# The two ends of an eight-core decoder trunk: activations handed over with features as rows, against tokens as rows with transposes on the chip

## The chip, the cores and the metric

The kernel runs on all 8 cores of one Trainium2 chip, each core on its own share of the batch and without talking to the others. The metric is the device time in microseconds of the slowest core, from one launch. The layout of the inputs and outputs in HBM is the host's affair: a host-side transpose of `x` and of `y` lies outside the metric, in the kernel before (where there is none) and in the changed one alike.

## The reference, cut to what matters

The reference is one inference step of a two-layer decoder trunk on a prompt group (8 sequences of 2048 tokens) and a sample group (128 sequences of 4 tokens), with 1024 features a token. Only the ends matter here: what goes in first and what comes out last.

```python
def _trunk(x, pos, s5_re, s5_im, ret, hg, conv, p):
    ...
    for layer in range(DEPTH):
        h = _rmsnorm(x, p['norm_mix'][layer])
        ...
        x = x + y.astype(x.dtype)          # S5 + retention mixer, or HGRN2 mixer
        h = _rmsnorm(x, p['norm_ffn'][layer])
        y, buf = _conv_ffn(h, conv[layer], ...)
        x = x + y.astype(x.dtype)
    x = _rmsnorm(x, p['norm_final'])
    return x, ...

def _rmsnorm(x, w):
    xf = x.astype(F32)
    y = xf * lax.rsqrt(jnp.mean(xf * xf, axis=-1, keepdims=True) + NORM_EPS)
    return (y * w.astype(F32)).astype(x.dtype)
```

Each core takes one prompt sequence and 16 sample sequences (64 tokens), so its `x` is 2048 x 1024 and 64 x 1024 numbers in float32, and its `y` is as large.

## The kernel before

**Stages.** Each core works through its prompt in two segments of 1024 tokens; the 64 sample tokens ride along in the first. `_body` runs, for each segment: `load_x`, then layer 0 (`mixer_ab`, `ffn`), layer 1 (`mixer_c`, `ffn`), and `final`. The residual stream stays in on-chip memory the whole segment as `xT`, with features on the 128 partitions (8 blocks, `KT`) and tokens along the free axis. The tokens are cut into chunks: c0 and c1 of 512 prompt tokens, and in the first segment c2 with the 64 sample tokens.

**The start of a segment (`load_x`).** HBM holds `x` with tokens as rows, so each tile of 128 tokens is loaded to a staging buffer (`xst`, two of them, in the arena) with rows of 4 KB, turned by 8 float32 transposes on TensorE into two PSUM banks, and copied by two ScalarE copies to `xT`. Eight such tiles make a segment, and a ninth of 64 tokens in the first. A barrier ends it.

**The norm (`rmsnorm`).** For each chunk ScalarE squares 8 feature blocks, TensorE sums them over the features with 8 matmuls against a matrix of ones, ScalarE makes the reciprocal root with Ln and Exp, and VectorE scales the 8 blocks (`scalar_tensor_tensor`). There is one buffer of squares. The first `rmsnorm` of a segment is the first thing in `mixer_ab`; the weights of its projection (`w_in_ab`) come through four staging buffers and are cast by ScalarE behind the norm.

**The end of a segment (`final`).** The last `rmsnorm` writes `hF` in float32; each tile of 128 tokens is turned back by 8 transposes, copied out of PSUM to one of two buffers (`ost`), half by ScalarE and half by VectorE, and stored with rows of 4 KB. Then comes a barrier, on which every engine waits for all stores to have landed, and then the next segment.

**What sets the order.** Each engine runs its instructions in the order in which the program was written; `Sched` adds the semaphore waits from the tiles that an operation reads and writes. All DMAs are issued by one queue, SyncE's (SP), in that order: a DMA that waits holds back those behind it. `Sched.op` and `Sched.dma` record everything, so that in the profile nearly every instruction has line L173, and the waits L168 (for an engine) and L170 (for a DMA); the tile names tell the operations apart.

Of the kernel before, what the change touches and what calls it, by code (L numbers as in the profile page):

```python
# [8 lines left out]
AF = mybir.ActivationFunctionType  # L9
ALU = mybir.AluOpType  # L10

NCORES = 8
D = 1024
KT = 8
SEQ = 2048
NSEG = 2
SEGT = SEQ // NSEG
NSMP = 64
NSS = 16
# [260 lines left out]
class Prog:  # L280
# [86 lines left out]

    def _declare_dram(self):
        d = self.din
        self.xp = d("xp", [SEQ, D])  # L370
        self.xs = d("xs", [NSMP, D])
        self.consts_d = d("consts", [128, NCONST])
        self.wg_d = d("wg", [2, D, DFF])
        self.wu_d = d("wu", [2, D, DFF])
        self.wd_d = d("wd", [2, DFF, D])
        self.conv0_d = d("conv0", [2, 32, DFF])
        self.w_in_ab = d("w_in_ab", [D, 2560])
        self.glu_w = d("glu_w", [512, 512])
        self.w_out_ab = d("w_out_ab", [D, D])
        self.s5_sp = d("s5_sp", [128, 48])  # L380
        self.s5_BT = d("s5_BT", [2, 128, 2048])
        self.s5_CT = d("s5_CT", [2, 128, 2048])
        self.s5re0 = d("s5re0", [NSS, 2048])
        self.s5im0 = d("s5im0", [NSS, 2048])
        self.ret0 = d("ret0", [NSS, 4, 128, 128])
        self.pos_d = d("pos", [128, NSS], I32)
        self.cpos_d = d("cpos", [128, SEGT])
        self.w_in_c = d("w_in_c", [D, 4096])
        self.w_out_c = d("w_out_c", [D, D])
        self.hg0 = d("hg0", [NSS, 8, 128, 128])  # L390
        o = self.dout
        self.y_p = o("y_p", [SEQ, D])
        self.y_s = o("y_s", [NSMP, D])
        self.conv_p = o("conv_p", [2, 2, DFF])
        self.conv_s = o("conv_s", [2, 32, DFF])
        self.s5re_p = o("s5re_p", [16, 128])
        self.s5im_p = o("s5im_p", [16, 128])
        self.ret_p = o("ret_p", [4, 128, 128])
        self.s5re_s = o("s5re_s", [NSS, 2048])
        self.s5im_s = o("s5im_s", [NSS, 2048])  # L400
        self.ret_s = o("ret_s", [NSS, 4, 128, 128])
        self.hg_p = o("hg_p", [8, 128, 128])
        self.hg_s = o("hg_s", [NSS, 8, 128, 128])

    def _alloc(self, es):
        nc = self.nc
        sb = lambda name, shape, dt=F32: es.enter_context(nc.sbuf_tensor(name, shape, dt))
        self.consts = Tile("consts", sb("consts_sb", [128, NCONST])[:])
        self.xT = [Tile("xT%d" % c, None) for c in range(3)]
        xT_full = sb("xT", [128, KT, W0])  # L410
        self.xT_ap = xT_full
        self.identb = Tile("identb", sb("identb", [128, 128], BF16)[:])
        self.onesb = Tile("onesb", sb("onesb", [128, 128], BF16)[:])
        self.tails = Tile("tails", sb("tails", [128, 2, 2, FT])[:])
        self.Sret = Tile("Sret", sb("Sret", [128, 4, 128])[:])
        self.Sretb = Tile("Sretb", sb("Sretb", [128, 4, 128], BF16)[:])
        self.s5carry = Tile("s5carry", sb("s5carry", [128, 2, 16])[:])
        self.Shg = Tile("Shg", sb("Shg", [128, 8, 128])[:])
        self.Shgb = Tile("Shgb", sb("Shgb", [128, 8, 128], BF16)[:])
        arena_t = sb("arena", [128, ARENA_WORDS])  # L420
        self.arena = Arena(arena_t, ARENA_WORDS)
        self.ps = [Tile("ps%d" % i, es.enter_context(nc.psum_tensor("ps%d" % i, [128, 512], F32))[:]) for i in range(8)]
# [48 lines left out]
        return self.xT_ap[:, k0:k1, c0:c0 + n]  # L471

    def load_x(self, seg):
        ar = self.arena
        m = ar.mark()
        stg = Rot([ar.alloc("xst%d" % i, [D]) for i in range(2)])
        ident = self.C("ident")
        tiles = [(self.xp[seg * SEGT + t * 128: seg * SEGT + (t + 1) * 128, :], 128, t // 4, (t % 4) * 128) for t in range(8)]
        if seg == 0:
            tiles.append((self.xs[:, :], NSMP, 2, 0))  # L480
        banks = Rot([self.ps[6], self.ps[7]])
        for (src, rows, c, off) in tiles:
            st = stg.next()
            self.dma(st.ap[0:rows, :], src, writes=[st])
            for half in range(2):
                b = banks.next()
                for q in range(4):
                    k = half * 4 + q
                    self.tr(b.ap[:, q * 128:q * 128 + rows], st.ap[0:rows, k * 128:(k + 1) * 128], ident[0:rows, 0:rows],
                            [st, self.consts], [b])  # L490
                c0 = [0, 512, 1024][c] + off
                dst = self.xT_ap[:, half * 4:half * 4 + 4, c0:c0 + rows]
                srcv = b.ap.rearrange("p (q t) -> p q t", q=4)[:, :, 0:rows]
                self.cp("act", dst, srcv, [b], [self.xT[c]])
        self.sch.barrier()
        ar.release(m)

    def rmsnorm(self, seg, idx, out_tiles):
        sq, rs = self.sq, self.rs
        nwo = CL["nw"][0]  # L500
        eps_ap = self.C("eps")
        for (c, c0, n) in self.chunks(seg):
            s = sq.next()
            for k in range(KT):
                self.act(s.ap[:, k, 0:n], self.xcols(c, k, k + 1)[:, 0, :], AF.Square, [self.xT[c]], [s])
            b = self.ps[5]
            for k in range(KT):
                self.mm(b.ap[:, 0:n], self.onesb.ap, s.ap[:, k, 0:n], k == 0, k == KT - 1, [self.onesb, s], [b])
            r = rs.next()
            self.act(r.ap[:, 0:n], b.ap[:, 0:n], AF.Ln, [b], [r], bias=eps_ap, scale=1.0 / D)  # L510
            self.act(r.ap[:, 0:n], r.ap[:, 0:n], AF.Exp, [r], [r], scale=-0.5)
            for k in range(KT):
                self.stt(out_tiles[c].ap[:, k, 0:n], self.xcols(c, k, k + 1)[:, 0, :],
                         self.consts.ap[:, nwo + idx * 8 + k: nwo + idx * 8 + k + 1], r.ap[:, 0:n],
                         ALU.mult, ALU.mult, [self.xT[c], self.consts, r], [out_tiles[c]])

    def ffn(self, seg, layer):
        nc = self.nc
# [157 lines left out]
    def final(self, seg):  # L676
        ar = self.arena
        m0 = ar.mark()
        hF = [ar.alloc("hF%d" % c, [KT, 512 if c < 2 else NSMP]) for c in range(3)]
        self.rmsnorm(seg, 4, hF)  # L680
        osts = []
        for i in range(2):
            t_ = ar.alloc("ost%d" % i, [D])
            osts.append((t_, Tile("ostb%d" % i, t_.ap)))
        ost = Rot(osts)
        ident = self.C("ident")
        banks = Rot([self.ps[0], self.ps[1], self.ps[2], self.ps[3]])
        tiles = [(t // 4, (t % 4) * 128, 128, self.y_p[seg * SEGT + t * 128: seg * SEGT + (t + 1) * 128, :]) for t in range(8)]
        if seg == 0:
            tiles.append((2, 0, NSMP, self.y_s[:, :]))  # L690
        for (c, off, rows, dst) in tiles:
            oa, ob = ost.next()
            for half in range(2):
                b = banks.next()
                for q in range(4):
                    k = half * 4 + q
                    self.tr(b.ap[0:rows, q * 128:(q + 1) * 128], hF[c].ap[:, k, off:off + rows], ident, [hF[c], self.consts], [b])
                self.cp("act" if half == 0 else "dve", oa.ap[0:rows, half * 512:(half + 1) * 512], b.ap[0:rows, :], [b],
                        [oa] if half == 0 else [ob])
            self.dma(dst, oa.ap[0:rows, :], reads=[oa, ob])  # L700
        self.sch.barrier()
        ar.release(m0)

# [1055 lines left out]
```

How the kernel before makes its waits and increments, by code:

```python
        def run(eng):  # L162
            h = handles[eng]
            for fn, waits, s, dk in self.ops[eng]:
                for d in waits:
                    if d[0] == "e":
                        v = pe_rank[d[2]] if d[1] == "pe" else d[2]
                        h.wait_ge(sems[d[1]], v)
                    else:
                        h.wait_ge(dsems[d[1]], d[2])
                if fn is None:
                    continue
                ins = fn()
                if dk is not None:
                    ins.then_inc(dsems[dk], 16)
                elif eng == "pe":
                    if s in pe_rank:
                        ins.then_inc(sems[eng], 1)
                elif eng != "sp":
                    ins.then_inc(sems[eng], 1)
```

## Time and profile before

| | us |
|---|---|
| median of 3 runs | 3966.26 (3964.29 to 4041.65) |
| profiled execution: span of the slowest core (core 7); no time of its own is listed beside its span | 3946.4 |
| spans of the eight cores | 3914.3 to 3946.4 |
| median less this span: what lies around it | 19.9 |
| TensorE busy | 2344.3 (59%) |
| VectorE busy | 2087.2 (53%) |
| ScalarE busy | 1409.8 (36%) |
| mean granted TensorE clock, core 7 | 0.733 |

The span runs from the first to the last instruction of a core. Busy time is the time in which an engine executed; the rest it waited. No engine is busy throughout, so the shares say little of a stage by themselves: the ends of the segments are read in the timeline.

### The profile page before, as it was taken

To read this page: it belongs to the slowest core of one execution; us is meant where nothing else is said; L and a number is where in the kernel's file an instruction comes from. 1 tells how busy PE (TensorE), PEld (TensorE's weight loads), DVE (VectorE), ACT (ScalarE), POOL (GpSimd) and SP (SyncE) were. 2 spreads that over 40 slices of the span, in tenths; PEclk is the share of its full clock that TensorE was granted. 3 is DMA by queue.
4 is the path that set the end of the run, shared out by engine and by line. 5 is a ranking of instruction groups with operands and counts; after the bars stand their busy time and mean duration, and the time that the engine had idled before them with its cause. 6 is when DMAs were issued, how large, how long until landed. Compare 5 with 4: busy or idle time off the path is not lost.

```text
span 3946.4 us, 46501 instructions; the slowest of 8 cores (3914.3 to 3946.4 us)
## 1 busy us (share of the span) xinstructions
PE 2344.3 (59%) x13207; PEld 1266.9 (32%) x13207; DVE 2087.2 (53%) x3413; ACT 1409.8 (36%) x2486; POOL 853.0 (22%) x1712
## 2 busy tenths in 40 slices
PE   4555132324898676475897456132346987874996
PEld 2224021212344243362343323021222432442343
DVE  2232896922565645432665323796934656452655
ACT  4442101023643545303643344101016535453742
POOL 0001275720110021130210001175721100210210
PEclk9885555556999868557999688555568997666998
DMA  3535100002631625563630352100016418132641
GB/s 97 137 86 150 54 1 1 0 5 90 169 104 42 177 58 150 131 167 103 170 113 21 115 149 65 56 0 0 1 43 178 138 38 211 50 82 91 192 118 43
DMA packets 566113, 354.68 MB, mean 90 GB/s; under 512 B 94316, under 2 KB 538340, under 8 KB 565604
## 3 DMA queue, kind: packets, MB, share of 16 engines
q1 hardware_dynamic: 565860, 351.71, 32.3%
q8 instruction: 109, 1.79, 0.2%
q14 instruction: 144, 1.18, 0.1%
HBM read 328.60 MB, written 23.06 MB: 89 GB/s over the span
## 4 chain that ended last, share of the span: by engine, by line
PE 33%; DVE 20%; DMA 14%; ACT 12%; issue 9%; POOL 8%; SPq 3%; DVEq 1%; ACTq 0%; POOLq 0%
PE ps L173 33%; DVE arena L173 19%; ACT arena L173 11%; POOL arena L173 7%; DMA arena<-w_in_c 4%; SPq L173 3%; DMA arena<-wu 3%; DMA arena<-w_in_ab 2%; DMA arena<-hg 1%; ACT L173 1%; DMA arena<-xp 1%; DVE Shg L173 1%; DMA arena<-ret 1%; DMA arena<-w_out_ab 1%; DVEq L168 1%
## 5 line engine op out<-in xcount | busy, mean ns | idle before, releaser
L173 PE MATMUL ps<-arena 128*128 128x512 bf16 (+6 forms) x11512 | 2081.9, 340 | 1147.0 <-POOL arena L173 504.8
L173 PEld LDWEIGHTS ps<-arena 128*128 128x128 bf16 (+3 forms) x11512 | 1080.1, 117 | 2132.5 <-issue 1436.3
L173 POOL TENSOR_TENSOR arena<-arena 128x512 bf16<-128x512 f32 (+5 forms) x777 | 559.3, 737 | 664.3 <-DVE arena L173 553.5
L173 ACT CAST arena<-arena 128x1024 bf16<-128x1024 f32 (+3 forms) x472 | 450.7, 974 | 556.4 <-PE ps L173 149.4
L173 ACT COPY arena<-ps 128x2 f32<-128x2 f32 (+9 forms) x394 | 123.6, 316 | 1107.0 <-PE ps L173 1065.5
L173 DVE TENSOR_TENSOR arena<-arena 128x2 f32<-128x2 f32 (+9 forms) x701 | 402.9, 592 | 184.0 <-ACT arena L173 120.8
L173 DVE SCALAR_TENSOR_TENSOR arena<-ps,consts_sb,arena 128x511 f32<-128x511 f32 (+3 forms) x392 | 289.7, 739 | 249.5 <-ACT arena L173 230.1
L173 DVE TENSOR_TENSOR arena<-ps,arena 128x512 f32<-128x512 f32 (+2 forms) x409 | 257.8, 656 | 309.0 <-PE ps L173 201.4
L173 ACT ACTIVATE arena<-arena 128x512 f32<-128x512 f32 (+3 forms) x512 | 270.3, 544 | 331.3 <-DVE arena L173 281.4
L173 DVE TENSOR_TENSOR xT<-xT,ps 128x512 f32<-128x512 f32 (+1 forms) x400 | 236.1, 594 | 269.1 <-PE ps L173 247.3
L173 POOL COPY arena<-arena 128x2 f32<-128x2 f32 (+4 forms) x174 | 34.7, 200 | 1385.5 <-ACT arena L173 1385.5
L173 DVE SCALAR_TENSOR_TENSOR arena<-xT,consts_sb,arena 128x512 bf16<-128x512 f32 (+3 forms) x200 | 131.6, 658 | 300.2 <-ACT arena L173 281.1
L173 ACT ACTIVATE arena<-ps,consts_sb 128x512 f32<-128x512 f32 (+1 forms) x298 | 205.2, 693 | 97.1 <-PE ps L173 73.2
L173 PE MATMUL ps<-arena,onesb 128*128 128x512 bf16 (+1 forms) x233 | 93.3, 552 | 211.7 <-ACT arena L173 211.7
L173 DVE TENSOR_TENSOR arena<-arena,ps 128x512 bf16<-128x512 f32 (+2 forms) x268 | 163.1, 610 | 102.5 <-PE ps L173 95.8
L173 DVE TENSOR_TENSOR_SCAN arena<-arena 128x512 f32<-128x512 f32 (+1 forms) x168 | 200.8, 1195 | 19.0 <-ACT arena L173 5.0
L173 PE MATMUL ps<-identb,arena 128*64 128x128 bf16 (+1 forms) x664 | 79.1, 300 | 154.0 <-DVE arena L173 136.7
L173 DVE CAST arena<-arena 128x1024 bf16<-128x1024 f32 (+1 forms) x161 | 109.3, 705 | 80.2 <-DMA arena<-w_in_c 79.9
L173 POOL TENSOR_TENSOR arena<-arena,consts_sb 128x512 bf16<-128x512 bf16 (+2 forms) x33 | 35.0, 1062 | 526.6 <-DVE arena L173 245.8
L173 PE MATMUL ps<-consts_sb,arena 128*128 128x128 f32 (+6 forms) x474 | 82.9, 342 | 83.0 <-DMA arena<-xp 30.8
L173 ACT ACTIVATE arena<-ps 128x512 f32<-128x512 f32 (+5 forms) x197 | 84.5, 453 | 102.5 <-PE ps L173 97.6
L173 ACT ACTIVATE arena<-xT 128x512 bf16<-128x512 f32 (+1 forms) x200 | 110.7, 553 | 26.9 <-DMA conv_s<-arena 6.5
(51 smaller groups left out, 1115.1 us busy)
## 6 DMA issues: line engine op xcount, KB each, us to landing
arena<-w_in_c SPq DMA_DIRECT2D x160, 512.0 KB, 6.9
arena<-wg SPq DMA_DIRECT2D x88, 512.0 KB, 5.5
arena<-wu SPq DMA_DIRECT2D x88, 512.0 KB, 6.1
arena<-wd SPq DMA_DIRECT2D x88, 512.0 KB, 4.4
arena<-w_in_ab SPq DMA_DIRECT2D x64, 512.0 KB, 6.6
arena<-w_in_ab SPq DMA_DIRECT2D x80, 256.0 KB, 6.2
arena<-xp SPq DMA_DIRECT2D x16, 512.0 KB, 3.7
arena<-w_out_ab SPq DMA_DIRECT2D x16, 512.0 KB, 5.2
```

What stands on the lines that cost most here:

```text
L168: h.wait_ge(sems[d[1]], v)
L173: ins = fn()
```

## The change

`x` comes with features as rows (`xp` is 1024 x 2048, `xs` 1024 x 64), and `y` goes back so. `load_x` has two DMAs a chunk that write straight to `xT`, 4 feature blocks each (128 partitions x 4 blocks x 512 tokens: 512 rows of 2 KB, 1 MB; for c2, rows of 256 B). The transposes, the copies out of PSUM, the staging buffers and the barrier of `load_x` are gone. Since two DMAs fill a chunk, there are two names for it (`xT`, `xTb`), and `rmsnorm` waits for both. `final` stores `hF` straight to HBM, two DMAs a chunk, each behind the last scaling of its chunk. Nothing between the ends is touched. `kernel` transposes on the host.

```diff
-        self.xp = d("xp", [SEQ, D])
-        self.xs = d("xs", [NSMP, D])
+        self.xp = d("xp", [D, SEQ])
+        self.xs = d("xs", [D, NSMP])
...
     def load_x(self, seg):
-        ar = self.arena
-        m = ar.mark()
-        stg = Rot([ar.alloc("xst%d" % i, [D]) for i in range(2)])
...
-        for (src, rows, c, off) in tiles:
-            st = stg.next()
-            self.dma(st.ap[0:rows, :], src, writes=[st])
-            for half in range(2):
-                b = banks.next()
-                for q in range(4):
...
-                    self.tr(b.ap[:, q * 128:q * 128 + rows], st.ap[0:rows, k * 128:(k + 1) * 128], ident[0:rows, 0:rows],
-                            [st, self.consts], [b])
...
-                self.cp("act", dst, srcv, [b], [self.xT[c]])
-        self.sch.barrier()
-        ar.release(m)
+        for (c, c0, n) in self.chunks(seg):
+            src = self.xp[:, seg * SEGT + c0:seg * SEGT + c0 + n] if c < 2 else self.xs
+            for k0 in range(0, KT, 4):
+                self.dma(self.xcols(c, k0, k0 + 4), src[k0 * 128:(k0 + 4) * 128, :].rearrange("(k p) t -> p k t", p=128),
+                         writes=[self.xT[c]] if k0 == 0 else [self.xTb[c]])
...
     def rmsnorm(self, seg, idx, out_tiles):
-                self.act(s.ap[:, k, 0:n], self.xcols(c, k, k + 1)[:, 0, :], AF.Square, [self.xT[c]], [s])
+                self.act(s.ap[:, k, 0:n], self.xcols(c, k, k + 1)[:, 0, :], AF.Square, [self.xT[c], self.xTb[c]], [s])
...
     def final(self, seg):
         self.rmsnorm(seg, 4, hF)
...
-                    self.tr(b.ap[0:rows, q * 128:(q + 1) * 128], hF[c].ap[:, k, off:off + rows], ident, [hF[c], self.consts], [b])
-                self.cp("act" if half == 0 else "dve", oa.ap[0:rows, half * 512:(half + 1) * 512], b.ap[0:rows, :], [b],
-                        [oa] if half == 0 else [ob])
-            self.dma(dst, oa.ap[0:rows, :], reads=[oa, ob])
+        for (c, c0, n) in self.chunks(seg):
+            dst = self.y_p[:, seg * SEGT + c0:seg * SEGT + c0 + n] if c < 2 else self.y_s
+            for k0 in range(0, KT, 4):
+                self.dma(dst[k0 * 128:(k0 + 4) * 128, :].rearrange("(k p) t -> p k t", p=128), hF[c].ap[:, k0:k0 + 4, 0:n],
+                         reads=[hF[c]])
         self.sch.barrier()
         ar.release(m0)
```

How the instructions then stand, at three places. First the DMA queue (SP) at the start of the program; `consts` are the constants of all stages, `w_in_ab` the weights of the first projection:

```order
 L186 UNCONDITIONAL_BRANCH
 L173 DMA consts_sb<-consts 128x2325
-L173 DMA arena<-xp 128x1024 x8
-L173 DMA arena<-xs 64x1024
+L173 DMA xT<-xp 128x4x512 x4
+L173 DMA xT<-xs 128x4x64 x2
 L173 DMA arena<-w_in_ab 128x8x128 x4
 L173 DMA arena<-cpos 128x1024
```

The nine loads to staging buffers have become six loads to `xT`, in the same place behind the constants.

Next the same queue where the first segment ends and the second begins; `conv_s` is an output of the last ffn, `y_p` and `y_s` are the stores of the result:

```order
 L173 DMA arena<-wu 128x8x128
 L173 DMA conv_s<-arena 32x2816
-L173 DMA y_p<-arena 128x1024 x8
-L173 DMA y_s<-arena 64x1024
-L173 DMA arena<-xp 128x1024 x8
+L173 DMA y_p<-arena 128x4x512 x4
+L173 DMA y_s<-arena 128x4x64 x2
+L173 DMA xT<-xp 128x4x512 x4
 L173 DMA arena<-w_in_ab 128x8x128 x4
 L173 DMA arena<-cpos 128x1024
```

Seventeen DMAs have become ten, and the order of the tensors is the same.

Last ScalarE between the final norm of the first segment and the first norm of the second; the activations on `ps,consts_sb` and `arena` are the Ln and the Exp, those on `xT` the squares:

```order
 L173 ACTIVATE arena<-ps,consts_sb 128x64
 L173 ACTIVATE arena<-arena 128x64
-L173 COPY arena<-ps 128x512 x8
-L173 COPY arena<-ps 64x512
-L173 COPY xT<-ps 128x4x128 x16
 L173 ACTIVATE arena<-xT 128x512 x8
 L173 ACTIVATE arena<-ps,consts_sb 128x512
```

Twenty-five copies have gone from between the two norms, and the squares of the second segment come right behind the last Exp of the first.

## Rows read from the trace of the kernel before

**Rows 1.** The page's head: span and instructions of the slowest core.

```profile
span 3946.4 us, 46501 instructions; the slowest of 8 cores (3914.3 to 3946.4 us)
```

**Rows 2.** The page's chain that ended last, shares by engine.

```profile
PE 33%; DVE 20%; DMA 14%; ACT 12%; issue 9%; POOL 8%; SPq 3%; DVEq 1%; ACTq 0%; POOLq 0%
```

**Rows 3.** Timeline of the start: start us, us, engine, line, operation, tiles, [idle before].

```profile
1.06 0.39 SPq L173 DMA_DIRECT2D consts_sb<-consts  x1
1.51 25.36 SPq L173 DMA_DIRECT2D arena<-xp  x8
...
7.41 0.23 DVE L173 CAST identb<-consts_sb 128x128 bf16<-128x128 f32 x1 [7.41 <-DMA consts_sb<-consts]
...
10.64 1.28 ACT L173 ACT_TABLE_LOAD   x1 [10.64 <-PE ps L173]
...
34.76 5.67 ACT L173 ACTIVATE arena<-xT 128x512 bf16<-128x512 f32 x8
...
64.01 1.03 ACT L173 CAST arena<-arena 128x1024 bf16<-128x1024 f32 x1
```

**Rows 4.** Timeline of four weight loads in flight (512 KB each, rows of 2 KB).

```profile
91.99 64.36 SPq L173 DMA_DIRECT2D arena<-w_in_ab  x38
97.64 1.04 ACT L173 CAST arena<-arena 128x1024 bf16<-128x1024 f32 x1 [5.73 <-DMA arena<-w_in_ab]
...
102.86 1.04 ACT L173 CAST arena<-arena 128x1024 bf16<-128x1024 f32 x1 [0.82 <-DMA arena<-w_in_ab]
```

**Rows 5.** Timeline where the first segment ends and the second begins.

```profile
2161.72 6.74 DVE L173 SCALAR_TENSOR_TENSOR arena<-xT,consts_sb,arena 128x512 f32<-128x512 f32 x8 [18.76 <-ACT arena L173]
...
2172.91 6.74 DVE L173 SCALAR_TENSOR_TENSOR arena<-xT,consts_sb,arena 128x512 f32<-128x512 f32 x8 [4.46 <-ACT arena L173]
...
2180.51 3.01 DVE L173 SCALAR_TENSOR_TENSOR arena<-xT,consts_sb,arena 128x64 f32<-128x64 f32 x8 [0.86 <-ACT arena L173]
...
2184.20 14.24 SPq L173 DMA_DIRECT2D y_p<-arena  x8
...
2200.35 0.51 SPq L173 DMA_DIRECT2D y_s<-arena  x1
2203.36 21.30 SPq L173 DMA_DIRECT2D arena<-xp  x8
...
2231.51 5.68 ACT L173 ACTIVATE arena<-xT 128x512 bf16<-128x512 f32 x8
...
2252.91 1.03 ACT L173 CAST arena<-arena 128x1024 bf16<-128x1024 f32 x1
```

**Rows 6.** Issues of stores by line: KB each, median us from issue to landing.

```profile
y_p<-arena SPq DMA_DIRECT2D x16, 512.0 KB, 2.7
```

**Rows 7.** GB/s in 40 slices of 3890 to 3947 us (the stores at the end).

```profile
GB/s 0 11 0 0 0 0 16 0 0 0 0 0 0 0 0 0 0 0 0 0 0 0 0 0 0 0 0 0 0 356 379 172 388 175 362 374 181 397 164 0
```

**Rows 8.** DMA of 122 to 142 us, where loads of 256-B rows dominate.

```profile
DMA packets 11941, 4.08 MB, mean 204 GB/s; under 512 B 7851, under 2 KB 11939, under 8 KB 11939
```

**Rows 9.** Timeline of the program's end.

```profile
3923.24 6.74 DVE L173 SCALAR_TENSOR_TENSOR arena<-xT,consts_sb,arena 128x512 f32<-128x512 f32 x8 [4.11 <-ACT arena L173]
...
3930.67 12.24 SPq L173 DMA_DIRECT2D y_p<-arena  x8
```

**Rows 10.** Timeline of TensorE after the second segment's load: the norm's matmuls, then projections.

```profile
2237.33 3.57 PE L173 MATMUL ps<-arena,onesb 128*128 128x512 bf16 x8 [6.45 <-ACT arena L173]
...
2248.12 3.32 PE L173 MATMUL ps<-arena,onesb 128*128 128x512 bf16 x8 [7.22 <-ACT arena L173]
...
2254.09 3.23 PE L173 MATMUL ps<-arena 128*128 128x512 bf16 x8 [2.64 <-ACT arena L173]
...
2260.00 2.33 PE L173 MATMUL ps<-arena 128*128 128x512 bf16 x8 [2.68 <-DVE arena L173]
...
2264.10 5.59 PE L173 MATMUL ps<-arena 128*128 128x512 bf16 x16 [1.77 <-ACT arena L173]
```

**Rows 11.** Stretch 1320 to 1340 us, loads of `w_in_c`: busy of engines, clock, DMA share, GB/s.

```profile
1320.00:1340.00 20.00, 15.87 (x65) 6.42 (x64) 12.28 (x18) 11.35 (x21) 0.38 (x2) 0.91 0.95 244
```

More of the change, by code:

```diff
@@ L391, in _declare_dram @@
         o = self.dout
-        self.y_p = o("y_p", [SEQ, D])
-        self.y_s = o("y_s", [NSMP, D])
+        self.y_p = o("y_p", [D, SEQ])
+        self.y_s = o("y_s", [D, NSMP])
         self.conv_p = o("conv_p", [2, 2, DFF])
@@ L409, in _alloc @@
         self.xT = [Tile("xT%d" % c, None) for c in range(3)]
+        self.xTb = [Tile("xTb%d" % c, None) for c in range(3)]
         xT_full = sb("xT", [128, KT, W0])
@@ L473, in load_x @@
     def load_x(self, seg):
-        ar = self.arena
-        m = ar.mark()
-        stg = Rot([ar.alloc("xst%d" % i, [D]) for i in range(2)])
[L477 to L481, printed above, removed]
-        for (src, rows, c, off) in tiles:
-            st = stg.next()
-            self.dma(st.ap[0:rows, :], src, writes=[st])
-            for half in range(2):
-                b = banks.next()
-                for q in range(4):
-                    k = half * 4 + q
-                    self.tr(b.ap[:, q * 128:q * 128 + rows], st.ap[0:rows, k * 128:(k + 1) * 128], ident[0:rows, 0:rows],
-                            [st, self.consts], [b])
-                c0 = [0, 512, 1024][c] + off
-                dst = self.xT_ap[:, half * 4:half * 4 + 4, c0:c0 + rows]
-                srcv = b.ap.rearrange("p (q t) -> p q t", q=4)[:, :, 0:rows]
-                self.cp("act", dst, srcv, [b], [self.xT[c]])
-        self.sch.barrier()
-        ar.release(m)
+        for (c, c0, n) in self.chunks(seg):
[3 more added lines that the diff above has]
+                         writes=[self.xT[c]] if k0 == 0 else [self.xTb[c]])
     def rmsnorm(self, seg, idx, out_tiles):
@@ L514, in rmsnorm @@
                          self.consts.ap[:, nwo + idx * 8 + k: nwo + idx * 8 + k + 1], r.ap[:, 0:n],
-                         ALU.mult, ALU.mult, [self.xT[c], self.consts, r], [out_tiles[c]])
+                         ALU.mult, ALU.mult, [self.xT[c], self.xTb[c], self.consts, r], [out_tiles[c]])
     def ffn(self, seg, layer):
@@ L680, in final @@
         self.rmsnorm(seg, 4, hF)
[L681 to L696, printed above, removed]
-                    self.tr(b.ap[0:rows, q * 128:(q + 1) * 128], hF[c].ap[:, k, off:off + rows], ident, [hF[c], self.consts], [b])
-                self.cp("act" if half == 0 else "dve", oa.ap[0:rows, half * 512:(half + 1) * 512], b.ap[0:rows, :], [b],
-                        [oa] if half == 0 else [ob])
-            self.dma(dst, oa.ap[0:rows, :], reads=[oa, ob])
+        for (c, c0, n) in self.chunks(seg):
[3 more added lines that the diff above has]
+                         reads=[hF[c]])
         self.sch.barrier()
@@ L829 @@
         m = {
-            "xp": np.ascontiguousarray(inp["x_prompt"][b]),
-            "xs": np.ascontiguousarray(inp["x_sample"][NSS * b:NSS * (b + 1)].reshape(NSMP, D)),
+            "xp": np.ascontiguousarray(inp["x_prompt"][b].T),
+            "xs": np.ascontiguousarray(inp["x_sample"][NSS * b:NSS * (b + 1)].reshape(NSMP, D).T),
             "consts": consts,
@@ L848 @@
     B = _cores
-    y_p = np.stack([R[b]["y_p"] for b in range(B)])
-    y_s = np.concatenate([R[b]["y_s"].reshape(NSS, 4, D) for b in range(B)])
+    y_p = np.stack([R[b]["y_p"].T for b in range(B)])
+    y_s = np.concatenate([R[b]["y_s"].T.reshape(NSS, 4, D) for b in range(B)])
     conv_p = np.stack([R[b]["conv_p"] for b in range(B)], axis=1)
```

## The prediction

> **What bounds the kernel now.** I read the page's head and the chain that ended last, then the timeline at the four places that the change touches: two starts of a segment and two ends. The chain has no single owner: TensorE holds a third of it, VectorE a fifth, DMA 14% [rows 2] of a span of 3946.4 us [rows 1]. So an edit is worth what it takes off the chain at its own place, and nothing else. The edited places lie on the chain by construction, since nothing runs beside them: at the start no engine has other work until `x` is there, at the seam of the segments a barrier empties the chip, and at the end only the stores are left. What a place loses is therefore taken off the time one for one, until the next thing is late.
>
> **The start.** The reader is to see that the constants land at 7.41, that the eight loads are then issued in trickles until 26.9 (two staging buffers, each freed by transposes that wait for PSUM, which waits for ScalarE), and that the first square starts at 34.76 [rows 3]. After the change the queue holds the constants and then, without any wait, `x`. Chunk c0 is 2 MB, four times 512 KB. The nearest rows for rows of 2 KB are the four loads of `w_in_ab` that are issued together at 91.99: their casts start at 97.64 and 102.86, the first and the last of four, so 512 KB lands each 1.74 us (301 GB/s) once the stream runs, and 2 MB takes 10.9 us from the issue [rows 4]. Behind the constants the stream already runs: c0 lands at 7.41 + 4 x 1.74 = 14.4. ScalarE's table load of 1.28 us, which now waits behind a copy's operand, will wait behind `x` instead and stay on the path, so the first square starts at 14.4 + 0.1 + 1.3 = 15.8, against 34.76: **19.0 us**. Bounds: at the old trickle (eight loads in about 27 us, 3.4 each) c0 lands at 21.0, worth 12.4; at the rate of the stores at the end (up to 397 GB/s in a slice [rows 7], 1.32 us for 512 KB) at 12.7, worth 20.7. I take the loads' row, since it has the same direction and the same row length.
>
> What is late next: c1 must be there one chunk of the norm later. Chunks follow each other 11.2 us apart (VectorE's scaling starts at 2161.72 and 2172.91 [rows 5]), so c1 is wanted at 27.0, and lands at 14.4 + 7.0 = 21.4. The sample chunk and the weights come behind it in the queue; the first cast stands 29.3 us behind the first square (64.01 less 34.76), at 45, and 4.5 MB of `x` are through by 23. So nothing takes the place of the wait, and the DMAs are hidden by ScalarE's squares. The 72 transposes and 18 copies cost nothing more than this: they sat in the same interval.
>
> **The seam, stores.** The last scaling of c1 ends at 2172.91 + 6.74 = 2179.65 and that of c2 at 2180.51 + 3.01 = 2183.52; the stores, which have to pass through transposes, two copies and two buffers, are issued from 2184.20 on, and the last has landed when the queue moves on at 2203.36 [rows 5]. After the change c0's two stores leave at 2168.5 under the norm of c1. Those of c1 leave at 2179.7: a store of 512 KB lands 2.7 us after its issue [rows 6], and each 512 KB more takes 1.35 at some 390 GB/s [rows 7], so 2 MB land at 2179.7 + 2.7 + 3 x 1.35 = 2186.5. The 256 KB of `y_s` now have rows of 256 B, of which the trace has only loads: where they dominate, 204 GB/s [rows 8], hence 1.3 us more, 2187.8; with the queue's own steps I take 2188.0. Gain 2203.4 - 2188.0 = **15.4 us**. Bounds: best, c2's stores land 2.7 after their own issue, 2186.3, worth 17.1; worst, all stores at 204 GB/s and `y_s` at half that, 2179.7 + 2.7 + 3 x 2.57 + 2.6 = 2192.7, worth 10.7.
>
> The Trainium skill, page "DMA: Bandwidth & Descriptors", section "Specifications", has a rule against this part: transfers under 512 B do not reach line rate, since the DMA engine then reads, modifies and writes. The trace has 204 GB/s for short rows against 301 for those of 2 KB, which is a loss of a third and, for loads, no more; for stores no row here shows it. If `y_s` went at half the 204, the sum below would be 1.3 us smaller.
>
> **The seam, loads.** From the issue at 2203.36 to the first square at 2231.51 it takes 28.15 us now [rows 5]. After, 2 MB issued on an empty queue take 10.9 [rows 4] and the step to ScalarE 0.1, so 11.0; the table is the right one there, as it is now. Gain **17.2 us**. Bounds: at the old trickle 13.6 for c0, worth 14.4; at the stores' rate 2.7 + 3 x 1.35 = 6.8, worth 21.3. The queue behind it: the first cast comes 21.4 us after the first square (2252.91 less 2231.51), some 32 us after the issue; before it pass 4 MB of `x` (17.9 us) and four weight loads of 512 KB in rows of 512 B at 244 GB/s or more [rows 11], 8.6 us, together 26.5. That is hidden with 6 us to spare, the thinnest cover of the change.
>
> **TensorE's clock.** At the seam TensorE now does 136 transposes (72 at the end of the one segment, 64 at the start of the other) before the norm. The matmuls after them quicken: 8 take 3.57, 3.32, 3.23 and 2.33, then 16 take 5.59 [rows 10]. Without the transposes TensorE idles longer before them, and if all ran at the first pace the loss would be 0.25 + 0.34 + 1.24 + 1.55 = 3.4 us. The norm's matmuls, nearer to the rise, stay, so I charge **1.0 us** (bounds 0 and 3.4).
>
> **The end.** The last scaling ends at 3923.24 + 6.74 = 3929.98; the eight stores are issued from 3930.67 to 3942.91 [rows 9], the last landing near 3945.3, 1.1 before the span's end at 3946.4. After, only c1's two stores are left: 3930.0 + 0.1 + 6.75 = 3936.8, and 3937.9 with the 1.1: **8.5 us**. Bounds: at 204 GB/s 2.7 + 3 x 2.57 = 10.4, worth 4.9; at 397 GB/s 8.6.
>
> **The sum.** 19.0 + 15.4 + 17.2 + 8.5 - 1.0 = 59.1 us off the span of 3946.4, which makes 3887.3. The median of the runs is 19.9 us above this span; that lies around it and stays. Forecast: 3966.3 - 59.1 = 3907.2 us, 1.5% less. All worst bounds together give 12.4 + 10.7 + 14.4 + 4.9 - 3.4 = 39.0, so 3927; all best 20.7 + 17.1 + 21.3 + 8.6 = 67.7, so 3899.
>
> **Rivals.**
> *The loads of a chunk do not land in turn.* The queue may share its engines among all six loads, so that c0 is complete only when nearly all of `x` is. Then the start has 4.46 MB behind the constants: 7.41 + 14.8 + 1.4 = 23.6, worth 11.2; the seam loses the 7.0 us of c1. In all 59.1 - 7.8 - 7.0 = 44.3, so 3922. For it: of the four weight loads together in flight the first took 5.65 us (97.64 less 91.99), three times the step of the later ones. Against: the casts then follow evenly. Chance 0.10.
> *The new layout loads slowly (slower than before).* The rows of `x` lie 8 KB apart in HBM, a power of two, and all eight cores ask at once. If 4.2 MB come at a rate r, c1 sets the pace: the start ends 7.4 + 4.2/r + 1.4 after zero against 46.0 now, the seam 3.8 + 4.2/r after the issue against 39.4 now. That exceeds what the stores save (15.4 + 8.5, less 1.0 for the clock) from r = 87 GB/s downwards; at 75 GB/s the loss is 8.4/0.075 + 12.6 - 85.4 = 39 against 22.9 gained, so 3982. Against: `w_in_c` has rows of 512 B lying 16 KB apart and comes at 244 GB/s [rows 11]. Chance 0.02.
> The Trainium skill, page "DMA: Bandwidth & Descriptors", section "Latency and other measured facts", states that row pitches of large powers of two alias, 207 GB/s at 512 KiB down to 103 at 4 MiB; 8 KiB is not in its list. By its worst figure the loads would lose 8.7 us, and an estimate from it is 3952.
> *More than 2% faster.* That takes 79.3 us, 12 more than all best bounds; it would need a second effect, such as a clock granted earlier in the projections that follow. I see none in the rows: chance 0.06.
> *The change buys little,* because the weights are late at the seam: if `x` and the weights shared the queue so that the casts waited 10 to 20 us more, 40 to 50 would be left, about 3921. The 6 us of cover speak for it, the order of the queue against it. Chance 0.06.
>
> **How the numbers follow.** The forecast with its own bounds has 0.76. A measurement of this kernel can tell about 2% from no change, that is 79 us; the forecast and the two rivals at 3921 and 3922 all lie within it: same 0.92, faster 0.06, slower 0.02. The range goes from 3892, a little under the best bounds for the scatter of the runs, to 3932, over the worst bounds.
>
> **What would show it.** Right: first squares near 15.8 and, at the seam, some 30 us less between the scaling of c1 and the next segment's first square; landing of the 1 MB loads one after the other; first casts waiting for nothing. Wrong: squares of c1 that wait for a DMA, casts that wait for `w_in_ab` right after the norm, stores of `y_s` that hold the barrier past 2190, or a mean granted clock that differs from before's by more than a hundredth.

## The result, and the profile after

The changed kernel's five runs have a median of 3993.91 us (3897.49 to 4010.7), those of before, now also five, 4016.14 (3964.29 to 4041.65). In some executions of either kernel the cores of one die (in some, of both) run at a lower granted clock and take longer, which is why both medians lie far above the lowest runs, why the ratio is taken over the others, and why the profile below is not the one that came with the result but that of a second measurement of the same kernel (`e2_after_again`). The ratio is 0.9876, 95% interval 0.9839 to 0.9913: 1.2% less time, within the 2% that stands for no change.

The spans show the reason. First those of the profile that came with the result, by core and by die:

```profile
core 0: 3875.2 us, clock 0.731
...
core 7: 4005.3 us, clock 0.697
die 0 (median of its cores): 3891.1 us, clock 0.731
die 1 (median of its cores): 3970.7 us, clock 0.697
```

Then those of the second measurement:

```profile
core 2: 3884.4 us, clock 0.733
...
die 0 (median of its cores): 3875.0 us, clock 0.732
die 1 (median of its cores): 3873.8 us, clock 0.733
```

The execution that was profiled there took 3885.91 us, 1.5 more than its longest span. In that measurement the ratio is 0.9845 (0.9816 to 0.9873), and the median 3889.27 against 3954.34 of before.

The rows that answer to those of before are of core 2, the slowest of that second measurement. The start, to be read beside [rows 3]:

```profile
1.07 0.40 SPq L173 DMA_DIRECT2D consts_sb<-consts  x1
1.53 6.00 SPq L173 DMA_DIRECT2D xT<-xp  x4
...
16.62 1.28 ACT L173 ACT_TABLE_LOAD   x1 [16.62 <-DMA xT<-xp]
17.92 5.68 ACT L173 ACTIVATE arena<-xT 128x512 bf16<-128x512 f32 x8
28.72 5.66 ACT L173 ACTIVATE arena<-xT 128x512 bf16<-128x512 f32 x8
...
47.17 1.03 ACT L173 CAST arena<-arena 128x1024 bf16<-128x1024 f32 x1
```

The four loads go out within 6 us, the table load waits for `x`, and the squares of c1 follow those of c0 without a wait for a DMA; the first cast stands 29.3 us behind the first square, as before. The seam, beside [rows 5]:

```profile
2137.95 5.68 ACT L173 ACTIVATE arena<-xT 128x512 bf16<-128x512 f32 x8 [3.23 <-DMA conv_s<-arena]
...
2161.35 6.74 DVE L173 SCALAR_TENSOR_TENSOR arena<-xT,consts_sb,arena 128x512 f32<-128x512 f32 x8 [3.75 <-ACT arena L173]
2168.95 3.00 DVE L173 SCALAR_TENSOR_TENSOR arena<-xT,consts_sb,arena 128x64 f32<-128x64 f32 x8 [0.86 <-ACT arena L173]
...
2172.04 1.79 SPq L173 DMA_DIRECT2D y_s<-arena  x2
2177.94 2.29 SPq L173 DMA_DIRECT2D xT<-xp  x4
...
2186.49 5.68 ACT L173 ACTIVATE arena<-xT 128x512 bf16<-128x512 f32 x8 [17.64 <-DMA xT<-xp]
...
2207.64 1.03 ACT L173 CAST arena<-arena 128x1024 bf16<-128x1024 f32 x1
```

The queue goes on 5.9 us after `y_s` is issued; from there to the first square of the second segment it takes 8.55. The first cast is 21.2 us behind that square: no weight is late. The end, beside [rows 9], with the DMA of its last 40 us in 40 slices:

```profile
3870.06 6.74 DVE L173 SCALAR_TENSOR_TENSOR arena<-xT,consts_sb,arena 128x512 f32<-128x512 f32 x8 [3.82 <-ACT arena L173]
```

```profile
GB/s 0 23 0 0 0 0 0 0 0 0 0 0 0 0 0 0 0 0 0 0 0 0 281 375 375 381 393 293 0 0 0 0 78 360 389 381 385 385 119 0
...
y_p<-arena SPq DMA_DIRECT2D x4, 1024.0 KB, 5.4
```

The last scaling ends at 3876.8 and the span at 3884.4. c0's stores are gone before c1's begin.

**Where the time came from.** I read five stretches from the timeline of each core and took the mean of the eight: from zero to the first square; from there to the first square of the first segment's final norm; the seam, on to the first square of the second segment; the second segment, to its final norm's first square; and the rest to the end of the span. `e1_before_again` is the kernel before, profiled beside `e2_after_again`.

| mean of 8 cores, us | start | first segment | seam | second segment | end | span |
|---|---|---|---|---|---|---|
| before, first profile | 35.3 | 2109.5 | 81.4 | 1661.1 | 46.1 | 3933.4 |
| before, `e1_before_again` | 35.1 | 2115.6 | 81.4 | 1659.1 | 46.1 | 3937.4 |
| changed, `e2_after_again` | 16.8 | 2111.7 | 48.6 | 1659.6 | 37.4 | 3874.1 |
| difference of the last two | -18.3 | -3.9 | -32.9 | +0.5 | -8.7 | -63.3 |

### The profile page after: what moved, and what is told of

It is laid out like the page before. It is cut to its first block, busy times and chain, and to the rows that moved or that the text cites. A ratio compares the mean times of both kernels' runs of the same rounds, so it can differ in the third digit from the quotient of the medians.

```text
span 4005.3 us, 45651 instructions; the slowest of 8 cores (3875.2 to 4005.3 us)
## 1 busy us (share of the span) xinstructions
PE 2415.0 (60%) x12935; PEld 1252.8 (31%) x12935; DVE 2074.5 (52%) x3396; ACT 1384.3 (35%) x2435; POOL 851.5 (21%) x1712
## 4 chain that ended last, share of the span: by engine, by line
PE 37%; DVE 19%; DMA 13%; ACT 11%; issue 8%; POOL 7%; SPq 4%; DVEq 1%; ACTq 0%; POOLq 0%
PE ps L173 37%; DVE arena L173 18%; ACT arena L173 10%; POOL arena L173 7%; DMA arena<-w_in_c 5%; SPq L173 4%; DMA arena<-wu 2%; DMA arena<-w_in_ab 2%; ACT L173 1%; DMA arena<-hg 1%; DVE Shg L173 1%; DMA arena<-ret 1%; DMA arena<-w_out_c 1%; DMA xT<-xp 1%; DMA arena<-w_out_ab 1%
## 5 line engine op out<-in xcount | busy, mean ns | idle before, releaser
L173 PE MATMUL ps<-arena 128*128 128x512 bf16 (+6 forms) x11512 | 2207.7, 354 | 1137.9 <-POOL arena L173 504.7
L173 PEld LDWEIGHTS ps<-arena 128*128 128x128 bf16 (+3 forms) x11512 | 1111.9, 120 | 2216.7 <-issue 1841.2
L173 ACT COPY arena<-ps 128x2 f32<-128x2 f32 (+11 forms) x377 | 114.6, 307 | 1160.9 <-PE ps L173 1146.6
L173 PEld LDWEIGHTS ps<-arena,onesb 128*128 128x128 bf16 x233 | 26.3, 130 | 301.2 <-issue 299.4
```

Of the source, the lines that this page charges most:

```text
L173: ins = fn()
```

## The experiments

**Was anything given back between the ends?** The profile that came with the result raised the question: on the cores of its die 0 (0 to 3, granted clock 0.731 to 0.733) the ends were 59 us shorter, as forecast, but their first segment took 2117 to 2136 us against 2098 to 2118 on the same cores before, 19 more on the mean. So both kernels were run again without an edit.

> The kernel before, unchanged, once more. Theory A (the edits act at the ends alone; what lies between differs by chance from one execution to the next): from the first square of the first segment to the first square of its final norm, 2098 to 2118 us by core in the first profile of before, the mean over undisturbed cores moves by 5 us or more, towards the 2117 to 2136 of the changed kernel. Rival B (the changed kernel gives back 10 to 19 us between the ends each time): the mean stays at 2108, within 3. Both: start 35, seam (first square of the final norm to first square of the second segment) 81.5, end (from that norm's first square to the last instruction) 46.

Measured: the first segment's stretch 2115.6 on the mean of the eight cores (2107 to 2129), the ends as they were; the run took 3951.5 us with a longest span of 3950.0. The mean had been 2109.5 (2108 on cores 0 to 3), so the kernel before moves by some 6 us with no edit at all.

> The changed kernel, unchanged, once more. Both theories: start 17, seam 49, end 37.4, so 59 us off at the ends. Theory A: the stretch between the first square and the final norm of the first segment (2127 us mean on undisturbed cores in its first profile) comes nearer to the 2108 of before, or scatters by 5 us or more between profiles; the fast runs are 1.2 to 1.6% under before. Rival B: it stays at 2127, within 3, and the fast runs are 1.0 to 1.2% under before.

Measured: 2111.7 us (2103 to 2120), nearer to both profiles of before than to the 2127; start 16.8, seam 48.6, end 37.4; ratio 0.9845. Theory A holds and B falls: the 19 us belong to that one execution, whose die 1 was granted 0.697. What made that stretch longer on die 0 was not tried.

**The loads alone.** This is `load_x` and `rmsnorm` of the change, with `final` and the layout of `y` as before; the edit is shown against the changed kernel, cut:

```diff
-        self.y_p = o("y_p", [D, SEQ])
-        self.y_s = o("y_s", [D, NSMP])
+        self.y_p = o("y_p", [SEQ, D])
+        self.y_s = o("y_s", [NSMP, D])
...
+                    self.tr(b.ap[0:rows, q * 128:(q + 1) * 128], hF[c].ap[:, k, off:off + rows], ident, [hF[c], self.consts], [b])
```

> The loads of the change with the ends of before (y with tokens as rows, transposes and copies). Prediction's terms: start 19.0 less and seam 17.2 less than before, end as before: sum 36 us, 0.9%, times near 0.991. Theory A: start 17, seam 64 to 65, end 46, nothing else moves beyond chance. Rival B: as A at the ends, and 10 us or more are lost between the first square and the final norm of the first segment.

Measured: ratio 0.9914 (0.9895 to 0.9934), 34 us of the 3954.34 of before; start 17.1, seam 62.0, end 46.1, first segment 2111.3. The start and the seam give 18.0 and 19.5 against `e1_before_again`, where 19.0 and 17.2 were forecast; the seam came out 2 us under what I expected of this run. Of the 19.5, 18.0 lie behind the queue's going on (9.4 to the first square instead of 27.5), and 1.4 ahead of it, among transposes and stores that this edit leaves alone; why those were quicker was not followed up.

**The stores alone.** `final` of the change, with `load_x` and the layout of `x` as before; the edit is shown against the kernel before, cut:

```diff
-            self.dma(dst, oa.ap[0:rows, :], reads=[oa, ob])
+        for (c, c0, n) in self.chunks(seg):
+            dst = self.y_p[:, seg * SEGT + c0:seg * SEGT + c0 + n] if c < 2 else self.y_s
+            for k0 in range(0, KT, 4):
+                self.dma(dst[k0 * 128:(k0 + 4) * 128, :].rearrange("(k p) t -> p k t", p=128), hF[c].ap[:, k0:k0 + 4, 0:n],
+                         reads=[hF[c]])
```

> The stores of the change with the loads of before (x with tokens as rows, transposes and copies). Prediction's terms: seam 15.4 less and end 8.5 less than before: sum 24 us, 0.6%, times near 0.994. Theory A: start 35, seam 66 to 67, end 37.4. Rival B, if the early load is what is paid back: nothing is lost in the first segment, 2108 within 3.

Measured: ratio 0.9964 (0.9951 to 0.9977), 14 us; start 35.7, seam 66.9, end 37.3, so the ends are 22.7 us shorter, 1.3 under the 24 expected (start 0.6 longer, seam 14.5 and end 8.8 shorter). First segment 2116.4 and second 1663.7 are 0.9 and 4.6 longer than in `e1_before_again`, which leaves 17.2 of the mean span. Whether those 5 us are chance this run cannot say; in the changed kernel, which has the same stores, they are not there. At the ends the two halves add up: 37.5 for the loads and 22.7 for the stores, against 59.9 for both together.

**What holds the barrier at the seam.** The two stores of the sample result are left out:

```diff
-        for (c, c0, n) in self.chunks(seg):
+        for (c, c0, n) in self.chunks(seg)[0:2]:
             dst = self.y_p[:, seg * SEGT + c0:seg * SEGT + c0 + n] if c < 2 else self.y_s
```

> The changed kernel without the two stores of the sample result (y_s is left unwritten). In the second profile of the changed kernel the queue goes on 39.7 us after the first square of the first segment's final norm, 5.6 after y_s is issued. Theory (y_s, in rows of 256 B behind c1's stores, holds the barrier): without it the queue goes on when c1's stores have landed, or when the norm of the sample chunk is done at 34, whichever is later: 37.5 to 38.5, so 1.3 to 2.2 us less. Rival (the landing of c1's 2 MB holds it): nothing changes, within 0.4. Rival (rows of 256 B cost a rewrite of the memory's lines): 3 us less or more, down to 36.5.

Measured: the queue goes on at 37.8 instead of 39.7 (means of eight cores), 1.9 us earlier, as the theory had it. So `y_s` is what the barrier waits for last in the changed kernel, at a price of 1.9 us there for 256 KB in rows of 256 B. Two thirds of that came through to the first square, 47.3 against 48.6. The squares then wait for `x`, in this row of its slowest core (ScalarE's timeline):

```profile
2185.92 5.67 ACT L173 ACTIVATE arena<-xT 128x512 bf16<-128x512 f32 x8 [17.89 <-DMA xT<-xp]
```

**Do the loads land in turn?** The loads of c1 are put ahead of those of c0:

```diff
-        for (c, c0, n) in self.chunks(seg):
+        ch = self.chunks(seg)
+        for (c, c0, n) in [ch[1], ch[0]] + ch[2:]:
```

> The changed kernel with the loads of c1 put ahead of those of c0 at both starts. If loads land in turn, as the prediction's sum has it: the first square comes one chunk later, by 5 to 7 us at the start (16.8 to 22 to 24) and at the seam (48.6 to 54 to 56). If the loads share the engines and land together, as its first rival has it: within 1.5 us at both.

Measured: first square at 23.5 (22.5 to 24.4) and, at the seam, 54.9 (53.4 to 57.7): 6.7 and 6.4 us later. Of its slowest core, ScalarE's timeline at the start:

```profile
23.00 1.28 ACT L173 ACT_TABLE_LOAD   x1 [23.00 <-DMA xT<-xp]
24.30 5.68 ACT L173 ACTIVATE arena<-xT 128x512 bf16<-128x512 f32 x8
```

The loads land in the order of the queue; the first rival falls.

**The second segment's loads earlier.** What is left at the seam is the landing of `y_s` and then that of c0. The loads go into the first segment's `final` (cut; `load_x` gets a chunk to load, and is not called again at the second segment's start):

```diff
...
             for k0 in range(0, KT, 4):
                 self.dma(dst[k0 * 128:(k0 + 4) * 128, :].rearrange("(k p) t -> p k t", p=128), hF[c].ap[:, k0:k0 + 4, 0:n],
                          reads=[hF[c]])
+            if seg + 1 < NSEG and c == 0:
+                self.load_x(seg + 1, 0)
+        if seg + 1 < NSEG:
+            self.load_x(seg + 1, 1)
         self.sch.barrier()
```

> The changed kernel with the second segment's loads moved into the first segment's final norm: c0's behind the stores of c0, c1's behind those of y_s. Theory (at the seam the rest is the landing of y_s and then that of c0, one after the other; contention of loads and stores is small): the first square follows the barrier at 40 us after that norm's first square, against 48.6: 8 to 9 us less, 0.2%, start and end as they are; times near 0.982 of before. Rival (loads delay the stores that the barrier waits for): the barrier opens at 42 to 45, and 4 to 6 us are left.

Measured: ratio 0.9817 (0.9789 to 0.9844); the barrier opens at 42.7 and the first square follows at 42.8 (41.5 to 43.7), 5.8 us less than in the changed kernel. The rival is right. The interval overlaps that of the changed kernel (0.9816 to 0.9873), so the gain over it is read in the trace and not in the times. ScalarE's row at the seam, and the DMA issues of 2165 to 2184 us (the end of this seam), both of its core 2, the slowest; then the stores of 2192 to 2208 us of core 0:

```profile
2178.88 5.67 ACT L173 ACTIVATE arena<-xT 128x512 bf16<-128x512 f32 x8 [12.81 <-DMA y_s<-arena]
```

```profile
y_p<-arena SPq DMA_DIRECT2D x2, 1024.0 KB, 10.8
xT<-xp SPq DMA_DIRECT2D x2, 1024.0 KB, 12.5
```

```profile
y_p<-arena SPq DMA_DIRECT2D x2, 1024.0 KB, 7.1
```

The square now waits for `y_s`. The stores of c1, 1 MB each and issued behind loads still in flight, take 7.1 to 7.3 us to land on cores 0, 3, 4 and 6 and 10.7 to 10.9 on cores 1, 2, 5 and 7, against 5.4 to 6.1 for the same stores in the changed kernel. In each of the pairs 0 and 1, 2 and 3, 4 and 5, 6 and 7 the longer time is that of the core whose final norm begins later, by 12 to 14 us (in the changed kernel too: 5.7 to 6.1 against 5.4 to 5.5). That the neighbour's loads are in the way as well as the core's own would fit this; no run tried it.

**And the first loads ahead of the constants.** As the last run, and `x` first, in DMAs of two feature blocks, with a name for each block:

```diff
+        self.load_x(0, 0)
         self.dma(self.consts.ap, self.consts_d, writes=[self.consts])
-        self.cp("dve", self.identb.ap, self.C("ident"), [self.consts], [self.identb])
...
-            for k0 in range(0, KT, 4):
+            st = 2 if c < 2 else 8
+            for k0 in range(0, KT, st):
...
-                self.act(s.ap[:, k, 0:n], self.xcols(c, k, k + 1)[:, 0, :], AF.Square, [self.xT[c], self.xTb[c]], [s])
+                self.act(s.ap[:, k, 0:n], self.xcols(c, k, k + 1)[:, 0, :], AF.Square, [self.xT[c], self.xTb[c][k]], [s])
```

> As the run with the early load, and at the start c0 is loaded ahead of the constants, in DMAs of two feature blocks each, of which every square waits for its own block only; the cast of the identity, which waits for the constants, stands behind the memsets. Theory (the start is what lands first): squares from 6 to 7 us, VectorE's first scaling at 16 to 18, when the constants have landed, against 27.9 in the second profile of the changed kernel: 10 to 12 us less there, and 8 to 9 at the seam: times near 0.979 of before. Rival (TensorE's sums run in steps behind the loads and the constants land late): scaling at 21 or later, 7 us less or under.

Measured: ratio 0.9811 (0.979 to 0.9833); VectorE's first scaling at 19.8 (18.6 to 21.2) against 27.8, 8.0 us less, and the seam 41.9, 6.6 less. On its slowest core:

```profile
7.69 1.28 ACT L173 ACT_TABLE_LOAD   x1 [7.69 <-DMA xT<-xp]
8.99 5.69 ACT L173 ACTIVATE arena<-xT 128x512 bf16<-128x512 f32 x8
...
17.00 0.23 DVE L173 CAST identb<-consts_sb 128x128 bf16<-128x128 f32 x1 [12.31 <-DMA consts_sb<-consts]
```

```profile
14.82 3.57 PE L173 MATMUL ps<-arena,onesb 128*128 128x512 bf16 x8 [14.82 <-ACT arena L173]
```

Neither side was exact: the constants are there at 17.0, but the first square starts at 9.0 and not at 6 to 7, the eight squares run on end, and TensorE's sums are done only at 18.4. This version is the shortest of all, a mean span of 3865.6 against 3874.1 of the changed kernel and 3937.4 of before. So 8.5 us of the 14.7 at the two places (first squares 8.1 earlier, the seam 6.6) came through to the span; the first segment's stretch was 5.8 longer (2117.5 against 2111.7), no more than it moved between the two profiles of before. By the ratios this version cannot be told from the run with the early load alone, and its interval overlaps that of the changed kernel.

## Why the prediction was right or wrong, point by point

**The absolute time was wrong (3907.2 forecast, 3993.91 measured, above the range), and the step that failed is the one behind the sum:** "The median of the runs is 19.9 us above this span; that lies around it and stays." The median lay 106.6 us above the 3887.3 that the sum gives. Two things are wrong in that step.

First, the 19.9 do not lie around the span, though the table of the time before says so too. In all 66 executions whose spans are listed the time is 1.5 to 1.6 us above the longest span (3885.91 and 3884.4; 3951.5 and 3950.0). The other 18 can only have been the difference between the profiled execution and those of the median. With 1.5 in place of 19.9 the forecast would have been 3888.8, further still from 3993.91, and close to the 3889.27 of the second measurement.

Second, and this is what put the median above the range: what lies between the ends does not stay from one execution to the next. The prediction carried the profiled execution's clock over, charged 1.0 us for the clock, and left "the scatter of the runs" 5 to 7 us beyond its bounds. In the profile that came with the result (4006.88 us) start, seam and end are 17.2, 48.5 and 37.4 us on the mean of the cores, as in the second measurement. The time went in between, on die 1: cores 4 and 5 spent 2193 and 2201 us in the first segment, cores 6 and 7 1736 and 1742 in the second, each 75 to 90 more than in the second measurement. The stretch of 1000 to 1200 us on core 4, in the profile of the result and then in the second measurement (busy time and instructions of TensorE, its weight loads, VectorE, ScalarE and GpSimd, then granted clock, DMA share and GB/s):

```profile
1000.00:1200.00 200.00, 195.40 (x1050) 87.04 (x1048) 112.59 (x252) 97.81 (x185) 32.05 (x155) 0.81 0.43 120
```

```profile
1000.00:1200.00 200.00, 180.49 (x1153) 85.20 (x1151) 126.63 (x283) 108.09 (x214) 37.57 (x185) 0.97 0.43 122
```

TensorE was granted 0.81 instead of 0.97, was busy longer and did fewer matmuls. So the prediction's own last sign of being wrong came up: a mean granted clock that differs from before's by more than a hundredth (0.697 on the slowest core, 0.733 before). The edit is not needed for it: the kernel before took from 3944.19 to 4134.53 us in later runs, with 0.661 on a core of the longest. The execution of the median itself was not profiled; its slowest core was granted 0.704. Why a die is granted less in one execution than in another stays open.

As a difference the forecast stood: 1.5% less was said, 0.9876 (0.9839 to 0.9913) and 0.9845 (0.9816 to 0.9873) were measured, and both intervals hold 0.985.

**Start, 19.0 forecast: 18.3.** Bound and mechanism right. c0 landed a little later than the 14.4 worked out (the table load starts at 15.5 on the mean of the cores, at 16.6 on the slowest).

**Seam, stores, 15.4: 14.2** (the queue goes on at 39.7 instead of 53.9 after the norm's first square). The price of `y_s` behind c1's stores was put at 1.3 us and is 1.9 in the changed kernel. The 204 GB/s behind the 1.3 came from a stretch in which half of the bytes had longer rows (7851 packets under 512 B [rows 8], of 256 B each, are 2.0 of the 4.08 MB). Beside the Trainium skill's rule on transfers under 512 B ("DMA: Bandwidth & Descriptors", section "Specifications"), which gives no rate, the prediction had assumed half of the 204, 2.6 us; the run without `y_s` lies between the two. With the stores alone the queue goes on at 38.5, and there the 15.4 are met: `y_s` lands 3.8 to 4.0 us after its issue, in the changed kernel 4.1 to 4.9. So the 1.2 us that are missing appear only together with the new loads; how was not tried.

**Seam, loads, 17.2: 18.7** (from the queue's going on to the first square: 8.8 instead of 27.5). The nearest row, four weight loads, gave 301 GB/s; the loads of `x` took 8.8 us where 11.0 were worked out. Why the weights come more slowly at 92 us was not tried; by each core's own clock all eight load at much the same moment there (from 91 to 94 us), while at the seam their first squares lie up to 19 us apart.

**End, 8.5: 8.7.** Right; stores ran at 360 to 393 GB/s in the full slices, where 390 were taken from [rows 7].

**Clock, 1.0 lost: nothing.** The row of matmuls that answers to [rows 10], core 2 of the second measurement:

```profile
2192.30 3.42 PE L173 MATMUL ps<-arena,onesb 128*128 128x512 bf16 x8 [27.75 <-ACT arena L173]
2202.95 3.22 PE L173 MATMUL ps<-arena,onesb 128*128 128x512 bf16 x8 [7.22 <-ACT arena L173]
2208.81 3.33 PE L173 MATMUL ps<-arena 128*128 128x512 bf16 x8 [2.64 <-ACT arena L173]
2214.72 2.42 PE L173 MATMUL ps<-arena 128*128 128x512 bf16 x8 [2.58 <-DVE arena L173]
2218.91 5.50 PE L173 MATMUL ps<-arena 128*128 128x512 bf16 x16 [1.77 <-ACT arena L173]
```

Their sum is 17.9 us, before 18.0. On the cores where such rows make up the same 48 matmuls it is 17.5 to 18.7 us in the changed kernel and 17.6 to 19.9 in the first profile of before, so no loss of pace shows without the transposes.

**The sum:** 60.1 forecast at the ends and 1.0 taken off for the clock, 59.1; 18.3 + 32.9 + 8.7 = 59.9 measured in the traces of one measurement. That it comes so close is in part luck: the terms missed by -0.7, -1.2, +1.5, +0.2 and, for the clock, +1.0.

**The rivals.** Loads that land together: no, by the run with c1 first. Slow loading of the new layout: no, at the seam `x` came faster than the weights, though its rows lie 8 KB apart, and at the start only some 1 us later than worked out. The aliasing that the Trainium skill's page "DMA: Bandwidth & Descriptors", section "Latency and other measured facts", gives for larger powers of two does not show here. Late weights: no, the first casts keep their distance from the first squares (29.3 and 21.2 us). More than 2% faster: no.

## What to carry to other kernels

A layout that the host can hand over is worth what its staging costs where nothing runs beside it: here 60 us in three places and 63 of the mean span, with nothing clear of chance between them (3.9 us less and 0.5 more), though 272 transposes and their copies had gone. Two smaller edits show the limit of "one for one": of 22.7 us at the ends 17.2 reached the span in one execution, of 14.7 us 8.5 in another. Read a stage's gain from the same stage of several profiles: two profiles of one unchanged kernel differed by 6 us in a stretch that no edit touched. Forecast a difference or a ratio, and give an absolute time the scatter of the kernel's runs, the granted clock included: the spread of the runs of before was there to be seen (3964.29 to 4041.65).

## What was not expected of the hardware

At the seam 2 MB of `x` in rows of 2 KB were there for the first square 8.8 us after the queue went on, where the row taken for them, weights in rows of 2 KB, gave 11.0. The 1 MB stores of c1 that were issued behind loads on the same queue landed after 7.1 to 10.9 us instead of 5.4 to 6.1, so transfers moved to an earlier place were paid for in part by the stores that the barrier waits for. One die was granted a lower clock (0.697 on its cores' median, 0.731 on the other's) in the execution profiled for the result, and its slowest core took 4005.3 us, with the ends as short as ever. And 1.5 us lie between a kernel's longest span and its time, no more than 1.6 in 66 executions.
